# Queries of both heads in one transposed tile, scores contracted over 64 rows instead of 128 with zeros

**Profiler page.** The page is one execution under the profiler, slowest core; times in us unless marked ns, Lnnn a source line. Parts: engine busy times, 40 slices in busy tenths (PEclk is TensorE's granted clock), DMA queues, the critical chain, the costliest instruction groups (busy, mean ns, idle before and its releaser), DMA issues.

```text
span 1741.6 us, 26982 instructions
## 1 busy us (share of the span) xinstructions
PE 1655.3 (95%) x9894; PEld 1598.1 (92%) x9894; DVE 1156.2 (66%) x1988; ACT 667.8 (38%) x877; POOL 146.7 (8%) x196
## 2 busy tenths in 40 slices
PE   5999999889998999999899999899999988999997
PEld 2999999877888999999899999889999888999997
DVE  5788876733537888866878876756776858844334
ACT  3434322433325433323443422445555334444222
POOL 0000000031010000000010000032012000000000
PEclk8999999989999999999999999999999998999999
DMA  9566555754334666555566655543222333544342
GB/s 321 168 189 184 174 161 166 194 182 148 119 108 123 193 183 186 167 165 168 144 181 181 187 153 172 163 152 103 86 85 79 100 100 112 172 126 120 102 131 69
DMA packets 349442, 262.07 MB, mean 150 GB/s; under 512 B 15305, under 2 KB 326850, under 8 KB 349378
## 3 DMA queue, kind: packets, MB, share of 16 engines
q1 hardware_dynamic: 326178, 191.45, 37.8%
q0 software_dynamic: 18432, 67.12, 12.0%
q10 hardware_dynamic: 4768, 2.62, 0.5%
HBM read 258.01 MB, written 3.15 MB: 150 GB/s over the span
## 4 chain that ended last, share of the span: by engine, by line
PE 83%; DVE 9%; issue 2%; ACT 2%; SPq 1%; DMA 1%; POOL 1%; DVEq 0%; POOLq 0%; ACTq 0%
PE bank L1475 23%; PE bank L1477 23%; PE bank L1476 23%; PE bank L1596 2%; DVE w_lo L934 2%; DVE hk L1329 1%; PE bank L1493 1%; DVE xf L1337 1%; PE bank L1935 1%; SPq L476 1%; DVE rr L1060 1%; DVE osq L1374 1%; PE bank L1505 1%; PE bank L1610 1%; PE bank L1611 1%
## 5 line engine op out<-in xcount | busy, mean ns | idle before, releaser
L934 DVE TENSOR_TENSOR w_lo<-w_raw,w_hi 128x2048 fp32r<-128x2048 f32 (+1 forms) x188 | 389.3, 2071 | 314.0 <-ACT w_hi L611 312.3
L1475 PE MATMUL bank<-xh,w_hi 128*128 128x384 f32 x1568 | 535.3, 341 | 4.4 <-DVE w_lo L934 3.8
L1477 PE MATMUL bank<-xh,w_lo 128*128 128x384 f32 x1568 | 526.2, 336 | 0.0
L1476 PE MATMUL bank<-xl,w_hi 128*128 128x384 f32 x1568 | 525.8, 335 | 0.0
L611 ACT ACTIVATE w_hi<-w_raw 128x2048 fp32r<-128x2048 f32 (+1 forms) x188 | 325.4, 1731 | 276.5 <-PE bank L1477 272.2
L1475 PEld LDWEIGHTS bank<-xh,w_hi 128*128 128x128 f32 x1568 | 295.7, 189 | 10.1 <-issue 8.3
L1476 PEld LDWEIGHTS bank<-xl,w_hi 128*128 128x128 f32 x1568 | 295.8, 189 | 0.4
L1477 PEld LDWEIGHTS bank<-xh,w_lo 128*128 128x128 f32 x1568 | 295.4, 188 | 0.0
L957 DVE SCALAR_TENSOR_TENSOR acc<-ada,cond,acc 128x256 f32<-128x256 f32 x644 | 283.4, 482 | 9.8
L1475 PE MATMUL bank<-gg,w_hi 128*128 128x384 f32 x768 | 262.2, 341 | 0.0
L1476 PE MATMUL bank<-gg,w_hi 128*128 128x384 f32 x768 | 260.0, 339 | 0.0
(11 more groups left out here) (192 smaller groups left out, 1748.3 us busy)
## 6 DMA issues: line engine op xcount, KB each, us to landing
w_raw<-in_ffn_w SPq DMA_DIRECT2D x176, 512.0 KB, 5.0
ada<-in_ada_w POOLq DMA_DIRECT2D x128, 512.0 KB, 4.0
w_raw<-in_mix_w_in SPq DMA_DIRECT2D x56, 512.0 KB, 4.6
w_raw<-in_ffn_w SPq DMA_DIRECT2D x64, 384.0 KB, 3.6
w_raw<-in_ffn_w SPq DMA_DIRECT2D x64, 320.0 KB, 4.0
first_ada<-in_ada_w SPq DMA_DIRECT2D x8, 1024.0 KB, 12.4
w_raw<-in_mix_w_out SPq DMA_DIRECT2D x16, 512.0 KB, 4.5
bias<-in_na_rpb SPq DMA_DIRECT2D x16, 96.0 KB, 7.2
```

Source lines behind the costliest of these rows:

```text
L934: nc.vector.tensor_tensor(w_lo[slot][:, 0:size], w_raw[slot][:, 0:size], w_hi[slot][:, 0:size].bitcast(F32), ALU.subtract).then_inc(s_lo, 1)
L1475: nc.tensor.matmul(out, ah, bh, start=first, stop=False)
L1476: nc.tensor.matmul(out, ah, bl, start=False, stop=False)
L1477: return nc.tensor.matmul(out, al, bh, start=False, stop=last)
```

**Old kernel.**

| | us |
|---|---|
| median of 3 runs | 1742.31 (1740.89 to 1744.25) |
| the profiled execution | 1744.25, span 1741.6 |
| TensorE busy | 1655.3 (95%) |
| VectorE busy | 1156.2 (66%) |
| ScalarE busy | 667.8 (38%) |
| TensorE's share of the chain that ended last | 83% |
| TensorE busy from 340 to 500 us | 148.99 of 160 |
| TensorE busy from 440 to 460, 480 to 500 us | 20.00, 20.00 |

**Task.**

```python
def context_attention(q, k, v):
    ...
        s = jnp.einsum('bqhd,bkhd->bhqk', qi, k).astype(jnp.float32) * scale
        p = jax.nn.softmax(s, axis=-1).astype(v.dtype)
        return jnp.einsum('bhqk,bkhd->bqhd', p, v)
...
def neighbourhood_attention(q, k, v, ck, cv, rpb):
    ...
        s_loc = jnp.einsum('bwhd,brwkhd->bhwrk', qr, kw).astype(jnp.float32) * scale
        s_loc = (s_loc + bias[None].astype(jnp.float32)).reshape(B, H, GRID_W, kr * kc)
        s_ctx = jnp.einsum('bwhd,bphd->bhwp', qr, ck).astype(jnp.float32) * scale
        p = jax.nn.softmax(jnp.concatenate([s_loc, s_ctx], axis=-1), axis=-1).astype(v.dtype)
```

**Change tried.** The queries are stored once, in qT, with the two heads of a pair on partitions 0 to 63 and 64 to 127. The score products take the 64 partitions of their head from qT, kT and ckT, where they took all 128 from qz, kT and ckT. The product that adds the bias keeps its 128 rows. The two memsets of the zeros, their semaphore and TensorE's wait for it are gone, and a chunk of queries is copied from PSUM by two ACTIVATE of 128 partitions instead of four of 64. The tiles behind qT in the arena lie 6144 bytes lower in each partition.

```diff
--- before.py
+++ after.py
@@ -191,7 +191,7 @@
 
         start = arena[0]
 
-        qz = at("qz", [P, 2, 4, T])
+        qT = at("qT", [P, 4, T])
         kT = at("kT", [P, 4, T])
         vtok = at("vtok", [P, TB, NAW])
         fT = at("fT", [P, 4, T])
@@ -204,7 +204,6 @@
         prob = [at(f"prob{i}", [P, T]) for i in range(3)]
         probT = [at(f"probT{i}", [P, T]) for i in range(2)]
         smax = at("smax", [P, 24])
-        assert arena[0] + 2 * 24 * 4 <= SBUF_END
         ssum = at("ssum", [P, 24])
         srec = at("srec", [P, 24])
         ab = xf[:, :, :].rearrange("p k t -> p (k t)").rearrange("p (b g c) -> p b g c", b=TB, g=4)
@@ -287,7 +286,6 @@
         s_gl = sem("gl_ready")
         s_pj = sem("projection_copied")
         s_bias = sem("bias_ready")
-        s_qz = sem("query_zeros")
         s_ckT = sem("ck_turned")
         s_ckv = sem("ck_ready")
         s_nkT = sem("nk_turned")
@@ -698,16 +696,12 @@
                         nc.scalar.activation(vtok[:, 0:2, half * 256:half * 256 + 256],
                                              b0[:, :].rearrange("p (b n) -> p b n", b=2), ACT.Copy)
                         last = nc.scalar.activation(vtok[:, 2, half * 256:half * 256 + 256], b1[:, 0:256], ACT.Copy)
-                    elif part == 0:
-                        for h2 in range(2):
-                            rows = slice(HD * h2, HD * h2 + HD)
-                            for e, b in enumerate((b0, b1)):
-                                last = nc.scalar.activation(qz[rows, h2, 2 * half + e, :], b[rows, 0:T], ACT.Copy,
-                                                            scale=HD ** -0.5)
                     else:
-                        dst = (None, kT, None, fT)[part]
-                        nc.scalar.activation(dst[:, 2 * half, :], b0[:, 0:T], ACT.Copy)
-                        last = nc.scalar.activation(dst[:, 2 * half + 1, :], b1[:, 0:T], ACT.Copy)
+                        dst = (qT, kT, None, fT)[part]
+
+                        scale = HD ** -0.5 if part == 0 else 1.0
+                        nc.scalar.activation(dst[:, 2 * half, :], b0[:, 0:T], ACT.Copy, scale=scale)
+                        last = nc.scalar.activation(dst[:, 2 * half + 1, :], b1[:, 0:T], ACT.Copy, scale=scale)
                     last.then_inc(s_pj, 1)
 
                 def unit(t):
@@ -1248,9 +1242,6 @@
                                             gg[:, 4 + g, 0, :].bitcast(F32), ALU.subtract).then_inc(s_foe, 1)
 
                 copy_rows(s, 0)
-                for h2 in range(2):
-                    rest = slice(HD * (1 - h2), HD * (1 - h2) + HD)
-                    nc.vector.memset(qz[rest, h2, :, :], 0.0).then_inc(s_qz, 1)
                 next_lo(n0)
                 add_rows(s, 0)
                 dve.wait_ge(s_ckT, 1)
@@ -1722,20 +1713,21 @@
 
                 def scores(u):
                     pair, h2, what = units[u]
+                    rows = slice(HD * h2, HD * h2 + HD)
                     pe.wait_ge(s_pj, pj0[s] + (5 if pair >= 2 else 2))
                     if u:
                         pe.wait_ge(s_exp, u)
                     if what == 0:
-                        nc.tensor.matmul(scored[:, 0:P], qz[:, h2, pair, 0:P], kT[:, pair, 0:P],
+                        nc.tensor.matmul(scored[:, 0:P], qT[rows, pair, 0:P], kT[rows, pair, 0:P],
                                          start=True, stop=True).then_inc(s_sc, 1)
                         return
                     b = what - 1
-                    q = qz[:, h2, pair, NP_ + b * P:NP_ + (b + 1) * P]
-                    nc.tensor.matmul(scored[:, 0:NS_], q, kT[:, pair, NP_:T], start=True, stop=False)
+                    q = qT[rows, pair, NP_ + b * P:NP_ + (b + 1) * P]
+                    nc.tensor.matmul(scored[:, 0:NS_], q, kT[rows, pair, NP_:T], start=True, stop=False)
 
                     tab = bias[:, 2 * pair + h2, 2 - 2 * b:6 - 2 * b, :].rearrange("p r c -> p (r c)")
                     nc.tensor.matmul(scored[:, 0:NS_], anti, tab, start=False, stop=True)
-                    nc.tensor.matmul(scored[:, NS_:T], q, ckT[:, pair, :], start=True, stop=True).then_inc(s_sc, 1)
+                    nc.tensor.matmul(scored[:, NS_:T], q, ckT[rows, pair, :], start=True, stop=True).then_inc(s_sc, 1)
 
                 def turn(u):
                     n = 1 if units[u][2] == 0 else 3
@@ -1830,7 +1822,6 @@
                         if k in MIX0_UNITS[i]:
                             if MIX0_UNITS[i][k] == 0:
                                 pe.wait_ge(s_ckv, 1)
-                                pe.wait_ge(s_qz, 2)
                                 pe.wait_ge(s_bias, 4)
                             unit(MIX0_UNITS[i][k])
                         if (i, k) == (6, 5):
```

**After the run.** New time over old: 1.0091, so slower.

| | before | after |
|---|---|---|
| median, us | 1741.60 (4 runs) | 1757.69 (4 runs, 1756.44 to 1759.05) |
| ratio | | 1.0091, 95% interval 1.0074 to 1.0108 |
| span of the profiled execution | 1741.6 | 1753.0 |
| TensorE busy | 1655.3 | 1669.1 |
| VectorE, ScalarE busy | 1156.2, 667.8 | 1154.1, 665.4 |

The kernel is slower by 16.1 us by the medians, 12.9 to 18.8 us by the interval. The same number of matmuls takes TensorE longer, while VectorE and ScalarE have lost the 2.1 and 2.4 us that the memsets and copies took. The two profiled executions lie only 11.4 us apart, since the score products happened to start 2.8 us earlier in the one after (374.5 against 377.3 us). From the matmul ahead of the first score product to the second one behind the last, the traces show 120.6 us before and 134.7 us after, 14.1 us more.

The account below looks back on a forecast made before the run. TensorE was taken to bound the mixer stage. Removed memsets and copies counted 0, 80 shape changes at 0.10 us added 8 us, less 1 us hidden: +7 us, predicted 1749.3 us, range 1742.5 to 1753.0.

Parts of the forecast that it names:

- TensorE bounds the stage, so what is added there is added to the end: Mixer stage: TensorE busy without a pause from 440 to 500 us, so added time reaches the end; VectorE and ScalarE have room.
- The memsets and half of the copies are gone, about 4.6 us of VectorE and ScalarE, and give nothing: Head of the mixer stage: memsets 2.7 us, copies 1.9 us saved, swallowed by TensorE's 7.1 us ada wait or its work; 0.
- A product over half the rows takes the same time: Score matmuls: columns stay 128 or 256, so at half the rows the same 275, 380 and 274 ns.
- Each unit gains 2 or 4 changes of shape, 80 in all: Score products: 2 changes per context-query unit, 4 per latent-query unit; 8 x 2 + 16 x 4 = 80.
- Each change costs 0.10 us: TensorE tile-shape changes: 0.10 us each, read from gaps around the 128*64 value products; 8 us for 80.
- About 1 us is hidden by other waits: Gaps after the scores from changes of type, or other TensorE waits, hide part of the cost: 1 us taken off.
- The other side, that a change of rows is free and the kernel gets 1 us faster: Score stage: only column changes cost; shorter copies and missing memsets bring chunks 1 us earlier, 1741.3 us; no separate chance given.

**Why the direction was right and the size wrong.**

The main cause of the measured +16.1 us is the 80 changes of shape of TensorE's tile that the 64-row score products bring, at 0.195 us each (15.6 us) on an engine that has hardly a pause. With the same products over all 128 partitions, and everything else of the change kept (the scores of a pair's two heads are then not kept apart), the kernel took 1741.62 us, 1.0002 of the time before (0.9993 to 1.0012). With 48 changes in place of 80, by a mere reordering of the three products of a unit, it took 1751.25 us, 1.0058 of the time before; with 48 changes but 56 products of 64 rows instead of 40, the bias product reading only 64 rows so that half of the queries get no bias, it took 1750.34 us, 1.0061. The time follows the number of changes, not the number of narrow products.

- *TensorE bounds the stage, so what is added there is added to the end*: right. From the first to the last query-key product of the latent units the traces show 112.4 us before (384.1 to 496.5), 126.0 us after (381.2 to 507.2), 120.1 us with the bias product first (384.1 to 504.2), 120.1 us with the bias product over 64 rows as well (384.3 to 504.4) and 112.5 us with all 128 rows (381.7 to 494.2). The stretch from 440 to 500 us is not wholly without a pause, as the prediction had it: from 460 to 480 us TensorE is busy for 19.12 us of 20.
- *The memsets and half of the copies are gone, about 4.6 us of VectorE and ScalarE, and give nothing*: right. In the run with all 128 rows only this part is left, and the time is that of before. TensorE still waits near 366 us for the ada transfers behind GpSimd's bias windows: 7.1 us before, 5.9 us after. The first unit did start earlier in the profiled execution after the change (374.5 against 377.3 us), but the chain there runs over the bias transfer and GpSimd, not over the queries. With the same copies and no memsets it started at 374.9 us with all 128 rows, at 376.9 us with the bias product first and at 377.5 us with the bias product over 64 rows, so the copies and memsets do not set it, and no gain from it is seen over the repeated runs.
- *A product over half the rows takes the same time*: right. The bias product took 0.43 us from start to start at 128 and at 64 rows, wherever its neighbours had its own shape.
- *Each unit gains 2 or 4 changes of shape, 80 in all*: right. By the starts in the two traces each of the 16 latent units is longer by 0.77 or 0.78 us (1.43 to 2.21 us in the one shown), and seven of the eight units of context queries, which have 2 changes, by 0.39 us. The first of the eight is longer by only 0.01 us: in both traces the granted clock had fallen to 0.5 (1.2 GHz) while TensorE waited for the ada transfers, and this unit ran at 0.5 before and at 1.0 (2.4 GHz) after, where the clock rose at 374.4 us and not at 380.0. The 24 units together are longer by 15.2 us.
- *Each change costs 0.10 us*: this step failed. It measured 0.195 us, so 80 changes are 15.6 us where the prediction had 8. The price was read from the gap in front of the first record of the new shape, as between the projection and the value products (0.27 us where 0.17 is usual). That is only the first part. The first record of the new shape then loads its weights uncovered, and this shows one record later: in the trace after, the bias product's two records start 0.32 us apart (468.41, 468.73) where 0.22 was usual. Even the trace before had a sign of this. The four first records of the value products ran from 447.00 to 447.49, 0.49 us, where at the later spacing of 0.11 us they need 0.44 us. On the way back the transpose at 447.80 was followed at 447.97, 0.17 us later and not 0.11. In both this part was only 0.05 to 0.06 us. Their weight loads are also the shorter ones: 0.14 us for the value products (64 columns) and for the transposes (128 columns), against 0.18 to 0.19 us for the score products, so the number of columns alone does not explain it.
- *About 1 us is hidden by other waits*: right. The stretches between the units, where TensorE had waits before, became 1.1 us shorter in all, most of it in six places of 0.1 to 0.2 us, so that the stage grew by 14.1 us (120.6 to 134.7 us) and not by 15.2. With the price of 0.195 us the prediction's own sum would have been 15.6 - 1 = 14.6 us. The medians give 16.1 us, with an interval of 12.9 to 18.8 us that holds both; where the other 2 us between the trace of the stage and the medians lie, if they are there at all, is open.
- *The other side, that a change of rows is free and the kernel gets 1 us faster*: it did not happen; with 0.10 us in front of each new shape and 0.10 us behind its first record, a change of rows costs more here than the one of columns (0.10 and 0.06 us).

The Trainium skill, in TensorEngine Tiling (Array Packing), section Key Properties, says that changing the tiling mode, and not just the tile, drains the engine. The traces agree: after a change the weight load that used to start 0.21 us ahead starts only with its matmul, and the profile names no releaser for the wait but "issue", 0.33 us. Here too the pauses stood wherever the mode changed, and between two products of one mode they were gone.

**What to carry to other kernels.**

A contraction over 64 rows in place of 128 did not shorten a matmul: records of 256 columns started 0.22 us apart and records of 128 columns 0.11 us apart with either number of rows. It only added changes of shape, as its neighbours were full. For such a kernel, zeros that fill a tile to 128 rows are worth keeping when they are written once, off the critical path, or else all products of one shape should stand side by side so that a visit costs two changes. To price a change of shape from a trace, measure from the last start of the old shape to the second start of the new one and take off the usual spacings, since the load that is no longer covered shows only behind the first record.

**What was new about the hardware.**

A change from 128*128 to 64*128 or back cost 0.195 us for f32 products at the full granted clock (1.00 from 380 to 515 us; 0.78 us for the four changes in a latent unit), about half of it as a pause in front and half behind the first record, whose weight load nothing covers. At a change between 128*128 and 128*64 the second part was only 0.06 us, both ways, where the loads took 0.14 us and not 0.18 to 0.19. The start of a product on partitions 64 to 127 made no difference that the rows show: the 32 records of the latent query-key products, of both heads, lie between 376 and 480 ns with the median halfway, at 428, and the latent units of both heads are longer by the same 0.77 or 0.78 us.
